# Four projection tiles of the spatial gating unit moved into the score stage of the recurrence

### What does this kernel compute?

```python
h = rmsnorm(x, pre_mix_g)
ya, yb, yc = jnp.split(h @ w_in, [A_COLS, A_COLS + B_COLS], axis=-1)   # 11, 9 and 4 tiles of 128 columns
a_out = rwkv7_mixer(ya, ...)        # token shift, low-rank gates, delta-rule recurrence
b_out = moba_mixer(*jnp.split(yb, 3, axis=-1))
u, v = jnp.split(yc, 2, axis=-1)    # 256 columns each: two tiles for u, two for v
c_out = gmlp_mixer(u, v, ...)
x = x + rmsnorm(jnp.concatenate([a_out, b_out, c_out], -1) @ w_out, post_mix_g)

def gmlp_mixer(u, v, ln_g, ln_b, w_s, b_s):
    u, v = gelu(u), gelu(v)
    v = (v - mean(v)) * rsqrt(var(v) + eps) * ln_g + ln_b
    s = einsum('gts,bcsgd->bctgd', tril(w_s), v by chunks of 128 tokens) + b_s
    return u * s
```

### What was edited?

The four gating tiles leave the pairs (nine pairs become seven) and get a weight chunk of their own, `gmlp2`, in buffer slot 8. They are multiplied directly, one after each of the first four heads' score pieces, and leave through GELU on ScalarE. The gating chain (mean, variance, normalise, transpose, spatial product, multiply) follows: its sums run between score pieces, its transposes at the stage's end, its spatial products and gating after the first doubling level of the inversion. The token shifts are spread over the seven pairs in another order, the low-rank products move from pair 6 to pair 4, and all three `turned` rounds move behind the scores of heads 4 and 5.

```diff
-    ("win2", 24, 8, 4),
+    ("win2", 20, 8, 4),
     ("lora2", 0, 0, 6),
+    ("gmlp2", 4, 8, 0),
     ("wout2", 8, 8, 7),
...
-ORDER2 = [*range(12), *range(14, 24), 12, 13]
+ORDER2 = [*range(12), *range(14, 20), 12, 13]
+GMLP2 = [22, 23, 20, 21]
...
 def second_act / second_dve
-            for p in range(9):
+            for p in range(7):
...
-                if f >= 20:
-                    act.wait_ge(S["c21"], FAST["win2"][0] + p + 1)
-                    nc.scalar.activation(a(f)[:, TC:], a(f)[:, TC:], ACT.Gelu_apprx_tanh).then_inc(S["gelu"], 1)
-                    nc.scalar.activation(a(f + 1), a(f + 1), ACT.Gelu_apprx_tanh).then_inc(S["gelu"], 1)
...
+            shifts = {2: (0,), 3: (1, 2, 3), 4: (4, 5, 6), 5: (7, 8), 6: (9, 10)}
...
-        SHIFT2 = (RT, RT + 1, LO, GD, KT2, KT2 + 1, KT2 + 2, RT + 2, VT2, VT2 + 1, VT2 + 2)
-        LORA_PAIR = 6
+        SHIFT2 = (LO, GD, RT, RT + 1, KT2, KT2 + 1, KT2 + 2, RT + 2, VT2, VT2 + 1, VT2 + 2)
+        LORA_PAIR = 4
...
 def rwkv_tensor(pe)
+            def gmlp_product(n):
+                if n >= 2:
+                    pe.wait_ge(S["late_out"], 17 + n)
+                for k in range(8):
+                    mm = nc.tensor.matmul(PS[:, 6 + n % 2, :], weight_tile("gmlp2", 8 * n + k), H[:, k, :],
+                                          start=k == 0, stop=k == 7)
...
+                mm.then_inc(S["late"], 1)
+
+            def gate_sums():
+                pe.wait_ge(S["late_out"], 20)
+                for j in range(2):
+                    mm = nc.tensor.matmul(PS[:, 4, :], ones, GATE_IN[j], start=j == 0, stop=j == 1)
+                mm.then_inc(S["gmlp_pe"], 1)
...
-            turned(0)
             pe.wait_ge(S["late_out"], 18)
             within(0)
+            gmlp_product(0)
+            within(1)
+            gmlp_product(1)
+            within(2)
+            gmlp_product(2)
+            gate_sums()
+            within(3)
+            gmlp_product(3)
+            pe.wait_ge(S["gmlp_dve"], 2)
+            pe.wait_ge(S["late_out"], 21)
+            norm_sum(pe, lambda k: GSQ[k], 2, PS[:, 6, :])
+            within(4)
+            turned(0)
+            within(5)
             turned(1)
-            within(1)
-            within(2)
-            gating()
             turned(2)
-            for h in range(3, 6):
-                within(h)
+            gate_turned()
...
+                if n == 1:
+                    gating()
                 if n == 2:
+                    pe.wait_ge(S["gmlp_dve"], 5)
                     moba_scores(pe, 0)
...
 def rwkv_act(act)
+            for n in range(3):
+                gmlp_leave(n)
+            for j in range(2):
+                act.wait_ge(S["gmlp_dve"], j + 1)
+                nc.scalar.activation(GSQ[j], GATE_IN[j], ACT.Square).then_inc(S["squared"], 1)
+            gmlp_leave(3)
+            log_and_exp(act)
+            act.wait_ge(S["summed"], S.next("act", "summed"))
+            link(act, "act", nc.scalar.activation(GRSTD, PS[:, 6, :], ACT.Ln, bias=eps, scale=1.0 / (2 * P)))
+            nc.scalar.activation(GRSTD, GRSTD, ACT.Exp, scale=-0.5).then_inc(S["rstd"], 1)
             act.wait_ge(S["decays"], 3)
             for n in range(9):
                 act.wait_ge(S["tok_turn"], n + 1)
...
+            for j in range(2):
+                act.wait_ge(S["gmlp_pe"], j + 2)
+                nc.scalar.activation(GVTOK[:, :, j * P:(j + 1) * P], as_tiles(PS[:, 6 + j, :]), ACT.Copy
+                                     ).then_inc(S["g_turned"], 1)
             act.wait_ge(S["late_inputs"], LEVELS_IN)
             for j in range(PAIRS2):
                 nc.scalar.activation(IK[j], ident64.unsqueeze(1).to_broadcast([P, 8, 64]), ACT.Copy).then_inc(S["inv_start"], 1)
...
 def rwkv_dve(dve)
-                if p == 1:
-                    gmlp_normed()
...
             prepared(2)
-            masked(8, 16)
-            gmlp_gated()
-            masked(16, 24)
+            masked(8, 12)
+            gmlp_centred()
+            masked(12, 20)
+            gmlp_normed()
+            masked(20, 24)
             dve.wait_ge(S["tok"], 9)
...
+                if n == 1:
+                    gmlp_gated()
                 if n == 2:
                     moba_max(dve, 0)
```

More of the change, by code:

```diff
@@ L86 @@
 EXP_RING = 8
-LENT0 = CHUNK0["wout2"] - 1
+LENT0 = CHUNK0["gmlp2"] - 1
 LENT1 = CHUNK0["wout2"] + 1
@@ L103, in slot_use @@
         return slot, (held(slot) if slot < RING else 0) + m // EXP_RING + 1
-    m = g - EXP_END
+    if g == CHUNK0["gmlp2"]:
+        return 8, len(range(EXP_SLOTS.index(8), EXPERTS * EXP_CHUNKS - len(LENT_ONCE), EXP_RING)) + 1
+    m = g - EXP_END - (g > CHUNK0["gmlp2"])
     slot = (EXP_START + 2 + m) % RING
@@ L261, in chunk_loaded @@
             slot, uses = slot_use(g)
-            eng.wait_ge(S[f"loaded{slot}"], 16 * uses)
+            if slot == 8:
+                eng.wait_ge(S["con_in"], 16 + 16 * uses)
+            else:
+                eng.wait_ge(S[f"loaded{slot}"], 16 * uses)
             return slot_view(slot)
@@ L431, in three_blocks @@
         FAST, at = {}, 0
-        for _name, _pairs, _t, _s0, _s1, _pu in (("win1", PAIRS1, 20, 28, 4, 50), ("win2", 9, 32, 40, 44, 48),
+        for _name, _pairs, _t, _s0, _s1, _pu in (("win1", PAIRS1, 20, 28, 4, 50), ("win2", 7, 32, 40, 44, 48),
                                                  ("ffin2", 20, 32, 40, 44, 48), ("wo3", 3, 44, 24, 28, 16), ("pw3", 2, 36, 30, 6, 4),
@@ L2381, in three_blocks @@
         half64 = lambda h: slice(64 * (h % 2), 64 * (h % 2) + 64)
-        RT, KT2, VT2, LO, GD, MQ, MK, MV, MU, MG = 0, 3, 6, 9, 10, 11, 14, 17, 20, 22
+        RT, KT2, VT2, LO, GD, MQ, MK, MV, MU = 0, 3, 6, 9, 10, 11, 14, 17, 20
         lent = [ring[:, slot_use(g)[0], :, :].rearrange("p a b -> p (a b)").rearrange("p (k t) -> p k t", t=T)
@@ L2389, in three_blocks @@
         GRSTD = lent[2][:, 5, :]
+        GATE_IN = (lent[2][:, 6, :], lent[2][:, 7, :])
         MPT = lent[0].rearrange("p (b k) t -> p b k t", b=2)
@@ L2502, in second_tensor @@
             pe.wait_ge(S["c21"], fast_end("win2"))
-            pe.wait_ge(S["gelu"], 4)
             rwkv_tensor(pe)
@@ L2518, in second_act @@
             block1_norms_act(act)
-            for p in range(9):
+            for p in range(7):
                 f = ORDER2[4 + 2 * p]
-                fast_first_act(act, "win2", p, a(f), ACT.Gelu_apprx_tanh if f >= 20 else ACT.Copy,
+                fast_first_act(act, "win2", p, a(f), ACT.Copy,
                                low_rank_act if p == LORA_PAIR else None)
@@ L2525, in second_act @@
                     nc.scalar.activation(A[0:64, LO, :], A[0:64, LO, :], ACT.Tanh).then_inc(S["act_once"], 1)
+                if p == LORA_PAIR:
                     act.wait_ge(S["shifted"], SHIFT2.index(GD) + 1)
                     nc.scalar.activation(a(GD), a(GD), ACT.Sigmoid)
-                if f >= 20:
-                    act.wait_ge(S["c21"], FAST["win2"][0] + p + 1)
-                    nc.scalar.activation(a(f)[:, TC:], a(f)[:, TC:], ACT.Gelu_apprx_tanh).then_inc(S["gelu"], 1)
-                    nc.scalar.activation(a(f + 1), a(f + 1), ACT.Gelu_apprx_tanh).then_inc(S["gelu"], 1)
             rwkv_act(act)
@@ L2560, in second_dve @@
                         block1_out_dve(dve, k)
[L2561 to L2564, removed]
+                for n in shifts.get(p, ()):
+                    token_shift_dve(dve, n)
+                if p > 2:
                     if p == 6:
@@ L2571, in second_dve @@
             dve.wait_ge(S["quarter"], 7 * fast_end("win2"))
-            dve.wait_ge(S["gelu"], 4)
             nc.vector.tensor_tensor(as_tiles(WS), as_tiles(vcol("ws", 0, 512)),
@@ L2656, in late_query @@
                 for k in range(8):
-                    mm = nc.tensor.matmul(PS[:, j, :], weight_tile("win2", 176 + 8 * j + k), H[:, k, :],
+                    mm = nc.tensor.matmul(PS[:, j, :], weight_tile("win2", 144 + 8 * j + k), H[:, k, :],
                                           start=k == 0, stop=k == 7)
                 mm.then_inc(S["late"], 1)
-            for j in range(2):
-                mm = nc.tensor.matmul(PS[:, 7, :], ones, a(MG + j), start=j == 0, stop=j == 1)
-            mm.then_inc(S["gmlp_pe"], 1)
+            def gmlp_product(n):
[4 more added lines that the diff above has]
+                                          start=k == 0, stop=k == 7)
+                    if n == k == 0:
+                        mm.then_inc(S["chunk_used"], 1)
+                mm.then_inc(S["late"], 1)
[4 more added lines that the diff above has]
+                mm.then_inc(S["gmlp_pe"], 1)
             for p in range(3):
@@ L2666, in rwkv_tensor @@
                 nc.tensor.matmul(PS[:, 4 + p, :], ones64, a(KSQ[p]), start=True, stop=True).then_inc(S["pe_sums"], 1)
-            pe.wait_ge(S["gmlp_dve"], 2)
-            norm_sum(pe, lambda k: GSQ[k], 2, PS[:, 7, :])
             for j in range(3):
@@ L2674, in rwkv_tensor, with gate_turned @@
```

(35 more changed lines are left out.)

### Where does the old version spend its time?

How to read it: one execution, slowest core, us unless ns; L and a number is a source line. 1 busy time by engine, 2 the same in 40 slices (tenths; PEclk the granted TensorE clock), 3 DMA queues, 4 the chain that set the end, 5 groups by cost and what they waited for, 6 DMA issues and landing times.

```text
span 3130.0 us, 36377 instructions
## 1 busy us (share of the span) xinstructions
PE 3051.3 (97%) x15038; PEld 1903.2 (61%) x15038; DVE 1342.2 (43%) x2438; ACT 515.7 (16%) x1123; POOL 1.4 (0%) x6
## 2 busy tenths in 40 slices
PE   8999989999999999999999999999999999999998
PEld 5865554334333333348675788888445655588887
DVE  3247530111110110135764544466258684364656
ACT  2122120011010010021323201002123202200000
POOL 0000000000000000000000000000000000000000
PEclk9999999999999999999979999999999999999999
DMA  6122379999999999962001222222221212222221
GB/s 264 64 78 99 129 295 422 428 428 428 428 429 429 428 428 429 428 263 83 1 29 55 81 81 84 105 81 84 81 81 54 81 54 81 81 81 81 81 81 54
DMA packets 43006, 584.58 MB, mean 187 GB/s; under 512 B 4768, under 2 KB 6816, under 8 KB 7552
## 3 DMA queue, kind: packets, MB, share of 16 engines
q1 hardware_dynamic: 42752, 582.38, 45.8%
q0 software_dynamic: 128, 0.39, 0.0%
HBM read 580.66 MB, written 2.10 MB: 186 GB/s over the span
## 4 chain that ended last, share of the span: by engine, by line
PE 86%; DMA 9%; DVE 3%; ACT 1%; issue 1%; SPq 0%; DVEq 0%; ACTq 0%
PE PS L488 21%; PE PS L1703 11%; PE PS L692 10%; DMA ring<-in_weights 9%; PE PS L300 8%; PE PS L1681 4%; PE PS L2266 4%; PE PS L1277 3%; PE PS L380 3%; PE PS L1626 2%; PE PS L354 2%; PE PS L1608 1%; PE PS L1052 1%; PE PS L1667 1%; PE PS L336 1%; PE PS L1222 1%
## 5 line engine op out<-in xcount | busy, mean ns | idle before, releaser
L488 PE MATMUL PS<-A 128*128 128x256 f32 x1336 | 298.2, 379 | 0.0
L488 PEld LDWEIGHTS PS<-A 128*128 128x128 f32 x1336 | 253.8, 190 | 35.2 <-issue 0.8
L1703 PE MATMUL PS<-A 128*64 128x512 f32 x1040 | 236.8, 598 | 1.0 <-ACT A L1743 0.4
L1785 DVE TENSOR_TENSOR A<-A,PS 64x512 f32<-64x512 f32 x64 | 44.2, 690 | 433.2 <-ACT A L1732 433.2
L488 PE MATMUL PS<-H,ring 128*128 128x256 f32 x784 | 185.3, 379 | 0.8 <-ACT A L1819 0.8
L692 PE MATMUL PS<-A 128*128 128x256 f32 x800 | 178.7, 379 | 0.0
L1703 PE MATMUL PS<-ring,A 128*64 128x512 f32 x752 | 171.6, 598 | 1.2 <-DMA ring<-in_weights 0.3
L692 PEld LDWEIGHTS PS<-A 128*128 128x128 f32 x800 | 152.0, 190 | 20.7
L488 PEld LDWEIGHTS PS<-H,ring 128*128 128x128 f32 x784 | 148.9, 190 | 22.2 <-issue 2.1
L692 PE MATMUL PS<-A,ring 128*128 128x256 f32 x712 | 159.8, 379 | 0.0
L2375 DVE SCALAR_TENSOR_TENSOR A<-A,vec 128x511 f32<-128x511 f32 (+14 forms) x240 | 156.9, 729 | 0.1
(11 more groups left out here) (515 smaller groups left out, 4018.8 us busy)
## 6 DMA issues: line engine op xcount, KB each, us to landing
ring<-in_weights SPq DMA_DIRECT2D x153, 2048.0 KB, 10.1
A<-in_weights SPq DMA_DIRECT2D x96, 2048.0 KB, 31.8
H<-in_weights SPq DMA_DIRECT2D x24, 2048.0 KB, 32.9
X<-in_x SPq DMA_DIRECT2D x1, 2048.0 KB, 12.9
A<-in_weights SPq DMA_DIRECT2D x2, 768.0 KB, 23.8
vec<-in_vec SPq DMA_DIRECT2D x1, 1047.0 KB, 11.1
A<-in_ctx SPq DMA_DIRECT2D x1, 1024.0 KB, 19.2
out_y<-X SPq DMA_DIRECT2D x2, 512.0 KB, 2.9
```

The costliest lines, as they stand in the source:

```text
L488: mm = nc.tensor.matmul(pair_bank(name, p, n), w[:, k, :], x[:, k, :], start=k == 0 and not more, stop=k == 3, skip_group_check=more)
L1703: mm = nc.tensor.matmul(PS[CAP * up:CAP * (up + 1), c % 2, :], XS[:, k, CAP * b:CAP * (b + 1)], expert_tile(slot, 8 * (k % 4) + 4 * up), s ...
L1785: nc.vector.tensor_tensor(HID[:, c, :], SG[c % 2], PS[CAP:P, c % 2, :], ALU.mult).then_inc(S["hid"], 1)
```

### What were the times without the change?

| What | Before |
|---|---|
| Time, median of 3 (lowest to highest) | 3130.36 us (3129.46 to 3130.81) |
| Profiled execution: own time / span | 3131.81 us / 3130.0 us |
| Mean granted TensorE clock | 0.989 of full speed |
| Busy: TensorE matmul / weight load / VectorE / ScalarE | 97% / 61% / 43% / 16% of the span |
| Chain that ended last, by engine | TensorE 86%, DMA 9%, VectorE 3%, ScalarE 1% |

### What was predicted before the run?

TensorE was taken to bound the pairs, the new score stage and the inversion. Terms -24.2 - 4 + 23.4 + 2.5 - 1 gave about -3.5 us, or 3127 us, range 3121 to 3134 us.

### Did it help?

New time over old: 1.0017, so close to no change.

| What | Before | After |
|---|---|---|
| Time, median of 16 runs (lowest to highest) | 3130.64 us (3125.97 to 3137.24) | 3137.05 us (3129.20 to 3139.03) |
| Ratio after to before, 95% interval | | 1.0017 (1.0010 to 1.0024) |
| Profiled execution: own time / span | 3131.81 / 3130.0 us | 3137.81 / 3136.0 us |
| Mean granted TensorE clock | 0.989 | 0.990 |
| Busy: TensorE matmul / VectorE / ScalarE | 97% / 43% / 16% | 97% / 43% / 16% |

What follows compares the result with a forecast made beforehand.

Steps and rivals of the forecast that it cites:

- the pairs are bound by TensorE and two less give 24.2 us: Pairs: the same row returns every 12.1 us, VectorE keeps up; removing two pairs saves 24.2 us, all on the path.
- the new score stage is bound by TensorE at full clock and takes about 61 us: Score stage: pieces 21, tiles 28, gating sums 3.5, transposes 7, copies and fill 1.5, about 61 us instead of 37.8.
- the gating products stay on the path in the inversion: Inversion, bound by TensorE: the gating products' 2.6 us move into it and stay on the path, +2.5 in the sum.
- about 4 us: Score stage begins some 4 us earlier relative to the last pair; VectorE's normalising and first transposes move behind it.
- A first level at full clock gives back about 1 us: Inversion's first level: running at full clock gives back about 1 us, -1 in the sum.
- its way to the slower side: Between score stage and inversion TensorE rests some 4 us, clock falls to 0.50, costing about 8 us: 3135 us.
- one in which TensorE waits for VectorE's rounds and is slow in the later part: Score stage before, 37.8 us: TensorE waits for VectorE's rounds, later clock 0.50; 24 pieces need only about 21 us.

### Why was the prediction wrong?

The forecast was 3.5 us faster, 3127 us with a range to 3134; measured was 3137.05 us, 0.17% (5.3 us) slower by the ratio of the timed runs.

**Main cause.** The four gating tiles stand on TensorE's path in the score stage in full, and cost there what the two pairs had saved. Two pairs less gave 24.2 us. The score stage grew from 37.8 to 62.1 us, by 24.3: it took in four direct tiles (28.3 us) with the gating sums and transposes, and TensorE bounds it at full clock (busy 59.59 of 62.00 us). With half of the tiles' products left out the stage fell by 13.73 us, and the tiles' own time by 13.76: nothing of these products was hidden. A tile that costs 6.05 us in a pair costs 7.07 directly, so the move only pays by the idle and slow time that it fills, and there was just enough of that to break even. In a second profile of the kernel before the stage took only 32.4 us, and against that execution the move alone loses 5.5 us. Around this break-even stand losses of 2.5 us (gating products in the inversion) and 1.9 us (a weight load beside it), against a start that came 1.6 us earlier. So the stages' sum is 3.0 us longer than in the first profile of the kernel before and 9.2 us longer than in the second; 3 us more, at half clock, lie ahead of these stages.

**Right.** That the pairs are bound by TensorE and two less give 24.2 us (24.17). That the new score stage is bound by TensorE at full clock and takes about 61 us (62.1). That the gating products stay on the path in the inversion (2.5 forecast and measured; with them moved into TensorE's rest ahead of the inversion, that stage fell from 43.3 to 39.8 us, 0.9 us of which came from the load below).

**The step that failed: "about 4 us" for the earlier start of the stage.** 1.6 us came. The sum counted what leaves VectorE and TensorE there and overlooked a new wait: with seven pairs the last token shifts and the key products come behind the last pair (in the kernel before, the key products were made some 21 us ahead of its end, at 1500.2 us, and the gating mean sums gave TensorE work 1.6 us after it). TensorE waited 4.57 us for the key squares, the granted clock in that window fell to 0.66, and the next sums took 5.38 instead of 2.74 us. With five products of one of the attention's queries put into the rest the clock stayed at 1.00 and the stretch fell by 3.3 us.

**A term that was missing: 1.9 us of stalls.** Moving the gating into the inversion also moved what waits for it, the load of 2 MB of weights into the buffer that the gating uses. It ran beside products of 64x64, 96 of them in 2.8 us, and TensorE idled three times behind "issue". With the load put behind the inversion the stretch from the second level on took 28.79 us, to the hundredth what the kernel before takes, instead of 30.73. Over all profiles it took 28.77 to 28.79 us in the four without the load there and 29.83 to 30.73 us in the four with it. The Trainium skill, "Runtime: NRT & Kernel Launch", section Instruction fetch mechanics, says that a sequencer fetches its instructions through a DMA queue of its own and that the cost of crossing a 16 KiB boundary is mostly hidden; the trace agrees that there is such a queue, with blocks of that size (q8 instruction, 1.52 MB in the kernel after). In each profile with the load one block came late, 6.1 to 6.4 us after the one ahead of it instead of 3.4 to 4.8, and TensorE's first stall ended 1.4 to 1.6 us after it had landed. That the stalls go with the load is shown; that late fetches are all of them is likely by these times, and not tested.

**"A first level at full clock gives back about 1 us": 0.** The clock fell again in TensorE's rest of 4.4 us ahead of the inversion (0.58 in that window). The forecast had named such a fall as its way to the slower side, at 8 us and 3135 us, a time that its own range left out. The fall came, but cost 1.5 us and not 8, since VectorE sets the pace of the first products there (they start 2.4 us apart and wait for it, at half and at full clock). And it was no change: the first level took 10.1 us in both kernels, each with half clock in it, and 8.6 us in a run whose clock stayed at 1.00 there (with the gating products put into that rest, and the two other edits named below).

**What the sum rested on.** Its terms make -3.3 and not -3.5 us, since 61 less 37.8 is 23.2 and not 23.4. Against -3.3 the stages came out at +3.05: 2.4 us of the miss are the start, 2.95 the first level and the load, 0.9 the score stage (62.1 for 61); the 3 us ahead of the pairs were in no term. The forecast took the score stage before for one in which TensorE waits for VectorE's rounds and is slow in the later part. TensorE was busy there for 34.76 of 37.80 us, so its idle time was 3 us, and in the kernel after it is still 2.4: what the filling removed was mostly half clock (the mean clock went from 0.74 to 1.00). That part is the one that varies: a second execution of the kernel before had 0.93 for the stage's mean clock, and a stage 5.4 us shorter. A difference of some 4 us between terms of 24 was taken from one execution, and the time to be filled was known to no better than the gain.

With five query products put into the rest behind the pairs, the load behind the inversion and the gating products ahead of it, all three together, the kernel took 3129.18 us, ratio 0.9993 (0.9982 to 1.0003) to the kernel before: the losses around the move are mended, and the move itself is worth nothing that can be measured. The 3 us by which the profiled kernel after reached the pairs later are not forced by its code: with half of the tiles' products left out, and the same code ahead of the pairs, they started at 1407.6 us with a clock of 1.00 where the kernel after had 0.83. Left open is whether the change makes this half clock more frequent.

### What carries over to other kernels?

Work that is moved into a stage where an engine waits pays with the waiting that it fills, and the saving of the cheaper form that it leaves is lost: price both forms. First tell waiting from slow work: here the engine was busy for 34.76 of 37.80 us in the stage that was to be filled, at a mean clock of 0.74. Ask in several executions how long the stage is, since the half clock in it differed between two of one kernel (37.8 and 32.4 us). The Trainium skill, "Perfetto Trace Analysis", section Optimization Strategy, says that interleaving regimes whose most-contended engine differs may improve performance; here both were TensorE's by the trace, and the filled stage grew by what the other had lost. Before moving a chain, list what else hangs on it: what kept an engine busy where it stood, and which loads wait for its end.

### What did the runs show of the hardware?

- One kernel's score stage took 37.8 and 32.4 us in two executions, with the granted clock at 0.50 for about 31 and 13.6 us of that stage and the start of the inversion; the program was the same.
- A 2 MB load beside 64x64 matmuls (96 in 2.8 us) cost TensorE 1.0 to 1.9 us from the inversion's second level to its end (29.83 to 30.73 us in four profiles with it, 28.77 to 28.79 in four without), in the kernel after with an idle time of 0.30 us even some 8 us after the load had ended. The same load beside the score products of 256 columns, in the kernel before, left no idle time behind "issue".
- While that load ran, one block of 16 KB on the instruction queue came 6.1 to 6.4 us after the one ahead of it, against 3.4 to 4.8 us without the load.
- Two executions of the same code ahead of the pairs reached them at 1407.6 and 1411.1 us, with a granted clock of 1.00 and 0.83 in the window from 40 to 50 us.
